# Forward sweep of a two-direction state-space scan: mask and exponent products regrouped, y finished in PSUM and stored by accumulating transfers

**Profiler page.** How to read it: one execution, slowest core, us unless ns; L and a number is a source line. 1 busy time by engine, 2 the same in 40 slices (tenths; PEclk the granted TensorE clock), 3 DMA queues, 4 the chain that set the end, 5 groups by cost and what they waited for, 6 DMA issues and landing times. The chain is left out here.

```text
span 2827.7 us, 32173 instructions
## 1 busy us (share of the span) xinstructions
PE 2672.9 (95%) x12390; PEld 2146.4 (76%) x12390; DVE 1658.7 (59%) x2219; ACT 608.1 (22%) x871; POOL 988.0 (35%) x515
## 2 busy tenths in 40 slices
PE   8889999999999999987888999989989999999997
PEld 5778777778888888866775776578767888888885
DVE  6887555756556665676747986953475222222247
ACT  4222242311110011133232104632131110001111
POOL 2122225554333343541212432012645333333353
PEclk9999999999999999998999999999989999999998
DMA  3111132223222332221001343241322111111122
GB/s 139 39 51 45 51 142 82 97 82 98 97 89 91 102 96 96 97 101 61 31 30 38 112 127 112 99 177 45 116 93 90 53 45 47 50 52 45 52 69 102
DMA packets 88484, 228.88 MB, mean 81 GB/s; under 512 B 27520, under 2 KB 30720, under 8 KB 88384
## 3 DMA queue, kind: packets, MB, share of 16 engines
q1 hardware_dynamic: 52384, 172.81, 18.3%
q10 hardware_dynamic: 36000, 54.69, 6.1%
HBM read 197.98 MB, written 28.31 MB: 80 GB/s over the span
## 5 line engine op out<-in xcount | busy, mean ns | idle before, releaser
L215 POOL CAST w_hi<-w_raw 128x1024 fp32r<-128x1024 f32 x254 | 289.0, 1138 | 1774.6 <-PE ps L228 1755.8
L224 PE MATMUL ps<-a_hi,w_hi 128*128 128x512 f32 x2080 | 694.7, 402 | 47.3 <-PEq L2942 14.5
L217 POOL TENSOR_TENSOR w_lo<-w_raw,w_hi 128x1024 fp32r<-128x1024 f32 x254 | 696.0, 2740 | 20.3
L226 PE MATMUL ps<-a_lo,w_hi 128*128 128x512 f32 x2080 | 677.9, 393 | 0.0
L228 PE MATMUL ps<-a_hi,w_lo 128*128 128x512 f32 x2080 | 676.7, 393 | 0.0
L224 PEld LDWEIGHTS ps<-a_hi,w_hi 128*128 128x128 f32 x2080 | 391.4, 191 | 151.0 <-issue 58.3
L226 PEld LDWEIGHTS ps<-a_lo,w_hi 128*128 128x128 f32 x2080 | 396.1, 190 | 83.3
L228 PEld LDWEIGHTS ps<-a_hi,w_lo 128*128 128x128 f32 x2080 | 395.3, 190 | 84.3
L226 PE MATMUL ps<-g_b,w_hi 128*128 128x512 f32 x1216 | 412.6, 391 | 0.0
L224 PE MATMUL ps<-g_b,w_hi 128*128 128x512 f32 x1088 | 364.4, 392 | 11.2 <-DVE g_b L1806 11.2
L228 PE MATMUL ps<-g_b,w_lo 128*128 128x512 f32 x1088 | 362.1, 390 | 0.0
(11 more groups left out here) (459 smaller groups left out, 2682.2 us busy)
## 6 DMA issues: line engine op xcount, KB each, us to landing
w_raw<-in_wstream SPq DMA_DIRECT2D x254, 512.0 KB, 3.5
ada_w<-in_ada_w ACTq DMA_DIRECT2D x25, 512.0 KB, 3.5
ada_w_b<-in_ada_w ACTq DMA_DIRECT2D x25, 512.0 KB, 3.5
y_by_token<-y ACTq DMA_DIRECT2D x12, 512.0 KB, 3.3
x_res_b<-in_xT SPq DMA_DIRECT2D x2, 2048.0 KB, 11.2
x_block<-x_res_b SPq DMA_DIRECT2D x16, 256.0 KB, 3.0
z_rows<-ada_w ACTq DMA_DIRECT2D x8, 512.0 KB, 2.9
u_rows<-pad ACTq DMA_DIRECT2D x8, 512.0 KB, 4.2
```

The source lines that it names most:

```text
L215: pool.tensor_copy(k.w_hi[:, s, :], k.w_raw[:, s, :]).then_inc(k.w_high, 1)
L217: pool.tensor_tensor(k.w_lo[:, s, :], k.w_raw[:, s, :], k.w_hi[:, s, :].bitcast(F32), ALU.subtract).then_inc(k.w_split, 1)
L224: pe.matmul(o, w_hi, a_hi[:, c], start=first, stop=False)
L226: pe.matmul(o, w_hi, a_lo[:, c], start=False, stop=False)
```

**Old kernel.**

| what | value |
|---|---|
| median of 3 runs | 2826.25 us (2820.76 to 2831.7) |
| profiled execution, its own time | 2829.5 us |
| its span in the trace | 2827.7 us |
| mean granted TensorE clock | 0.976 |
| TensorE busy | 2672.9 us (95%) |
| VectorE busy | 1658.7 us (59%) |
| ScalarE busy | 608.1 us (22%) |
| GpSimd busy | 988.0 us (35%) |

**Computes.**

```python
def ssd_chunked(xs, dt, a, bm, cm, h0):
    acs = jnp.cumsum((dt * a).reshape(b, nc, CHUNK, g, r), axis=2)
    seg = acs[:, :, :, None] - acs[:, :, None, :]
    decay = jnp.exp(jnp.where(lower, seg, -jnp.inf))
    cb = jnp.einsum('bctgn,bcsgn->bctsg', cc, bc)
    y_diag = jnp.einsum('bctsgr,bcsgrp->bctgrp', cb[..., None] * decay, xdt)
    st = jnp.einsum('bcsgn,bcsgr,bcsgrp->bcgrpn', bc, jnp.exp(acs[:, :, -1:] - acs), xdt)
    # state from chunk to chunk: s * exp(acs[-1]) + st
    y_off = jnp.einsum('bctgn,bcgrpn,bctgr->bctgrp', cc, s_in, jnp.exp(acs))
    return y_diag + y_off, s_final

def bidir_ssd(...):
    return y_f + rev(y_b), s_f, s_b
```

**Change tried.** On TensorE a group's four mask products come first, then its four half-height products, with the two directions alternating; one signal follows per group. The second group's exponents stand between the two halves of the diagonal products, cb's products after them. VectorE scales the state's share of y in place in PSUM; the diagonal products accumulate on it. ScalarE copies the finished y out, and GpSimd stores it with a transfer that adds to y_tok; y_tok is no longer loaded in this sweep. ScalarE's moving tiles are made by halves.

```diff
         def _(sp):
             stream_load(sp, k, XBC_END + 4, UZ_END + 4)
             sp.wait_ge(s["z_out"], 16 * KT)
-            for i in range(NC):
...
-                sp.dma_start(y_of[i % 2], d.y_tok[i, :, :]).then_inc(y_in[i % 2], 16)
...
+            sp.wait_ge(s["d_out"], 16 * KT)
+            for i in range(SPLIT_EARLY):
+                if i:
                     sp.wait_ge(s["dlo"], i)
+                sp.dma_start(stage[:, :], d.u_scr[i, :, :]).then_inc(s["d_in"], 16)
...
         def _(pool):
             stream_split(pool, k, XBC_END + 2, UZ_END + 2)
+            pool.wait_ge(s["y_back"], 16 * NC)
+            for i in range(NC):
+                pool.wait_ge(s["y_ready"], NC + i + 1)
+                pool.dma_start(d.y_tok[i, :, :], y_of[i % 2], accum_op=ALU.add).then_inc(y_out[i % 2], 16)
...
-            def exponents(i):
-                pe.wait_ge(s["moving_ready"], i + 1)
-                for j in range(EXPS):
-                    g, r, use = j // 2, j % 2, EXPS * i + j
-                    if use >= 2:
-                        pe.wait_ge(s["e_ready"], use - 1)
...
-                    for out in outs:
-                        pe.matmul(out, ident_r, bc(masks[r], 1, HPG // 2), start=True, stop=False)
-                    for b, out in enumerate(outs):
-                        at = g * HPG + b * HPG // 2
-                        ins = pe.matmul(out, v.l_rows[rows, here(i)], moving[rows, at:at + HPG // 2, :], start=False, stop=True)
-                    ins.then_inc(s["d_done"], 1)
+            def exponents(i, g):
+                pe.wait_ge(s["moving_ready"], NGRP * i + g + 1)
+                out = [[k.ps[:, 2 * r + b, :].rearrange("p (h t) -> p h t", t=P) for b in range(2)] for r in range(2)]
+                for r in range(2):
+                    if i or g:
+                        pe.wait_ge(s["e_ready"], EXPS * i + 2 * g + r - 1)
...
+                    for b in range(2):
+                        pe.matmul(out[r][b], ident_r, bc(masks[r], 1, HPG // 2), start=True, stop=False)
+                for b in range(2):
+                    at = g * HPG + b * HPG // 2
+                    for r in range(2):
+                        rows = slice(r * P // 2, (r + 1) * P // 2)
+                        ins = pe.matmul(out[r][b], v.l_rows[rows, here(i)], moving[rows, at:at + HPG // 2, :], start=False, stop=True)
+                ins.then_inc(s["d_done"], 1)
...
                 if i + 1 < NC:
-                    exponents(i + 1)
-                    products_cb(i + 1)
+                    exponents(i + 1, 0)
                 pe.wait_ge(s["fore_ready"], i + 1)
                 for h in range(SSM_HEADS):
...
                     ins = pe.matmul(Xf[y_at][:, h * HDIM:(h + 1) * HDIM], weights[g][:, cols],
-                                    v.tok[:, i, VAL + h * HDIM:VAL + (h + 1) * HDIM], start=True, stop=True)
+                                    v.tok[:, i, VAL + h * HDIM:VAL + (h + 1) * HDIM], start=False, stop=True,
+                                    skip_group_check=True)
+                    if h == HPG - 1 and i + 1 < NC:
+                        exponents(i + 1, 1)
                 ins.then_inc(s["diag_done"], 1)
+                if i + 1 < NC:
+                    products_cb(i + 1)
...
+            def copy_out(i):
+                act.wait_ge(s["diag_done"], i + 1)
...
+                act.activation(y_of[i % 2], Xf[(i + 1) % 2], ACT.Copy).then_inc(s["y_ready"], 1)
+
+            for g in range(NGRP):
+                exps(0, g)
+                make_moving(1, g)
             copy_cb(0)
-            make_moving(1)
             for i in range(NC):
                 if i + 1 < NC:
-                    exps(i + 1)
+                    exps(i + 1, 0)
+                    if i + 2 < NC:
+                        make_moving(i + 2, 0)
+                    exps(i + 1, 1)
                     copy_cb(i + 1)
-                    if i + 2 < NC:
-                        make_moving(i + 2)
+                copy_out(i)
+                if i + 2 < NC:
+                    make_moving(i + 2, 1)
                 if i < SPLIT_EARLY:
                     act.wait_ge(s["d_in"], 16 * (i + 1))
                     act.activation(v.a_hi[:, i, :], stage[:, :], ACT.Copy).then_inc(s["dhi"], 1)
-                act.wait_ge(s["y_ready"], NC + i + 1)
-                act.dma_start(d.y_tok[i, :, :], y_of[i % 2]).then_inc(y_out[i % 2], 16)
...
-            def last_sum(i):
-                dve.wait_ge(s["diag_done"], i + 1)
-                dve.wait_ge(s["fore_added"], i + 1)
-                tt(y_of[i % 2], y_of[i % 2], Xf[(i + 1) % 2], ALU.add).then_inc(s["y_ready"], 1)
+            def low_part(i):
...
             for i in range(NC):
                 add_decays(i)
                 if i:
-                    last_sum(i - 1)
+                    low_part(i - 1)
                 dve.wait_ge(s["cb_ready"], i + 1)
...
-                tt(heads(fore_tmp), heads(Xf[(i + 1) % 2]), per_head(v.e_acs, i, 0), ALU.mult).then_inc(s["fore_ready"], 1)
-                dve.wait_ge(y_in[i % 2], 16 * (i // 2 + 1))
-                dve.wait_ge(s["fore_ready"], i + 1)
-                tt(y_of[i % 2], y_of[i % 2], fore_tmp, ALU.add).then_inc(s["fore_added"], 1)
+                y = heads(Xf[(i + 1) % 2])
+                tt(y, y, per_head(v.e_acs, i, 0), ALU.mult).then_inc(s["fore_ready"], 1)
```

More of the change, by code:

```diff
@@ L2359, in phase5 @@
         pooled = c_pad[:, :, EDGE:EDGE + GRID_W]
-        fore_tmp, cb = pad[:, 0:SEQ], pad[:, SEQ:SEQ + NGRP * P].rearrange("p (g t) -> p g t", g=NGRP)
+        cb = pad[:, SEQ:SEQ + NGRP * P].rearrange("p (g t) -> p g t", g=NGRP)
         y_odd = over("y_odd5", KT - 3)[:, :]
@@ L2367, in phase5 @@
         stage = k.ada_w
-        s = signals(nc, ctx, "p5", "chain xw_ready moving_ready d_done e_ready e_sum w_ready cb_done cb_ready off_done fore_ready fore_added "
-                                   "st_done state_ready diag_done y_ready y_back y_out0 y_out1 y_in0 y_in1 z_out d_out "
+        s = signals(nc, ctx, "p5", "chain xw_ready moving_ready d_done e_ready e_sum w_ready cb_done cb_ready off_done fore_ready "
+                                   "st_done state_ready diag_done y_ready y_back y_out0 y_out1 z_out d_out "
                                    "d_in dhi dlo x_done x_free0 x_free1 cleared area_in pooled")
         x_free = [s["x_free0"], s["x_free1"]]
-        y_in, y_out = [s["y_in0"], s["y_in1"]], [s["y_out0"], s["y_out1"]]
+        y_out = [s["y_out0"], s["y_out1"]]
         X, Xf = aux(k)
@@ L2397, in _ @@
             sp.wait_ge(s["z_out"], 16 * KT)
-            for i in range(NC):
[L2399 to L2404, removed]
-                sp.dma_start(y_of[i % 2], d.y_tok[i, :, :]).then_inc(y_in[i % 2], 16)
-                if i < SPLIT_EARLY:
-                    sp.wait_ge(s["d_out"], 16 * KT)
+            sp.wait_ge(s["d_out"], 16 * KT)
+            for i in range(SPLIT_EARLY):
+                if i:
                     sp.wait_ge(s["dlo"], i)
-                    sp.dma_start(stage[:, :], d.u_scr[i, :, :]).then_inc(s["d_in"], 16)
+                sp.dma_start(stage[:, :], d.u_scr[i, :, :]).then_inc(s["d_in"], 16)
         @block.gpsimd
@@ L2415, in _ @@
             stream_split(pool, k, XBC_END + 2, UZ_END + 2)
+            pool.wait_ge(s["y_back"], 16 * NC)
+            for i in range(NC):
+                pool.wait_ge(s["y_ready"], NC + i + 1)
+                pool.dma_start(d.y_tok[i, :, :], y_of[i % 2], accum_op=ALU.add).then_inc(y_out[i % 2], 16)
+            for q in range(2):
+                pool.wait_ge(y_out[q], 16 * NC // 2)
         @block.tensor
@@ L2453, in here @@
                 return slice(i * P, (i + 1) * P)
-            def exponents(i):
-                pe.wait_ge(s["moving_ready"], i + 1)
-                for j in range(EXPS):
-                    g, r, use = j // 2, j % 2, EXPS * i + j
-                    if use >= 2:
-                        pe.wait_ge(s["e_ready"], use - 1)
-                    if i and j == 0:
-                        pe.wait_ge(s["cb_ready"], i)
-                    rows = slice(r * P // 2, (r + 1) * P // 2)
-                    outs = [k.ps[:, 2 * r + b, :].rearrange("p (h t) -> p h t", t=P) for b in range(2)]
-                    for out in outs:
-                        pe.matmul(out, ident_r, bc(masks[r], 1, HPG // 2), start=True, stop=False)
-                    for b, out in enumerate(outs):
-                        at = g * HPG + b * HPG // 2
-                        ins = pe.matmul(out, v.l_rows[rows, here(i)], moving[rows, at:at + HPG // 2, :], start=False, stop=True)
-                    ins.then_inc(s["d_done"], 1)
+            def exponents(i, g):
[4 more added lines that the diff above has]
+                        pe.wait_ge(s["e_ready"], EXPS * i + 2 * g + r - 1)
+                    if i and g == 0 and r == 0:
+                        pe.wait_ge(s["cb_ready"], i)
+                    for b in range(2):
[6 more added lines that the diff above has]
```

(52 more changed lines are left out.)

**Forecast.** The prediction took a 15.7 us chain through a_hi and the low part to bound five chunks: +12, then -1.7 (one period), +1 (start), -2.5 (last chunk), about +1.5 (last store); sum +10, 2836 us, range 2818 to 2847.

**Outcome.** Run time went up by 0.87%.

The changed kernel takes 2850.32 us (median of 4 runs, 2847.35 to 2854.88) against 2828.97 us of the kernel before, measured beside it: the ratio of the two over all runs is 1.0087, 95% interval 1.0072 to 1.0102 (the two medians alone give 1.0075). It is slower by 0.9%, where about 0.35% was forecast with a range that ended at 2847.

A forecast was written before the change was run, and what follows sets the result against it.

The forecast's parts named there:

- a chain through a_hi and the low part, of 15.7 us: Forward sweep, from one second-group exponents' end to the next: cb, copies, a_hi, low part, weights, scaling, diagonal products, exponents; 15.7 us.
- Five chunks at +2.4 us, +12: Forward sweep, the five chunks the 15.7 us chain holds for: each +2.4 us over 13.3 us, together +12 us.
- One period without a low part falls to TensorE's own 11.6 us, -1.7: Forward sweep, the one period without a low part: bounded by TensorE's sum of about 11.6 us, -1.7 us.
- Sum +10 us: Whole kernel: all terms of the forecast added up, +10 us, giving 2836 us.
- The start, +1: Start of the forward sweep: ScalarE's moving work comes ahead of cb, +1 us.
- the last chunk, -2.5: Last chunk of the forward sweep: it loses the final sum's wait, -2.5 us.
- The last store, issued by GpSimd and accumulating, delays the stage's end by 1.5 us: End of the stage: the last store, now from GpSimd and accumulating, delays it by about 1.5 us, an estimate.
- A group's exponents take 1.7 us instead of 2.6: TensorE, per group: four masks in a row and half-height products side by side take about 1.7 us, an estimate.
- The strongest way to the other side: Forward sweep: a_hi copied early enough that VectorE's low part doesn't wait; all periods at TensorE's 11.6 us, about 2814 us.

**Why the prediction had the side right and the size wrong.**

The main cause of the slowdown is TensorE's clock, which the prediction left out. The changed kernel leaves TensorE idle for up to 4.3 us per chunk, and behind such a gap the granted clock was at its lower level: in five of the seven periods from one scaling of y to the next the mean was 0.50 to 0.88, where it had been 1.00 in all of them. When the idle was filled with repeated products and nothing else was changed, the clock stayed at 1.00 from the first scaling on and the time fell from 2850.3 to 2832.4 us (from 21.4 to 7.5 us above the kernel before, measured beside each), in spite of 17 us more of products (40 matmuls at 0.43 us). Between the first and the last scaling of y 119.6 us became 99.0 us. So about 20.6 of the 23.9 us that the steady part of the sweep lost are the clock's, and 3.3 us are what the change costs there at full clock.

The prediction's 2836 us lay on the right side of 2826, but it gave a loss of more than 0.5% only a chance of 0.30 and "within 0.5%" 0.55. Point by point:

- *The loop is closed by a chain through a_hi and the low part, of 15.7 us* (the terms given add up to 15.6). Right, and nearly exact: at full clock it measured 15.41 us (16.0 in the first period). With the low part moved behind the next chunk's weighing, the chain was gone, and the kernel took 2810.7 us against 2824.9 us of before. This is the root of the trouble, as without the wait there is no idle.
- *Five chunks at +2.4 us, +12.* Too high for the chain itself: at full clock the five periods with a low part took 77.6 us against 71.4 us before, +6.2. The forecast set 15.7 against 13.3 us five times, but in the trace of before the first of the five took 17.28 us and the other four 13.5 on average. So four of them became 1.9 us longer each (15.4), and the first 1.3 us shorter (16.0).
- *One period without a low part falls to TensorE's own 11.6 us, -1.7.* There are two, and they took 11.7 and 12.6 us before. At full clock they took 10.4 and 11.0 us, 2.9 us less together. In the changed kernel the first of them took 15.9 us, at a clock of 0.50.
- *Sum +10 us.* This is the step that failed. It priced every TensorE row at the full clock of the trace of before, while the chain that it described leaves TensorE without work for over a quarter of each period: 15.7 us of chain against 11.6 us of work. Those 4 us were in the prediction's own numbers, and the range had no case for what follows from them: 20.6 us.
- *The start, +1, and the last chunk, -2.5.* The start took 2.9 us more (12.86 against 9.95 us), at a granted clock of 0.73 against 1.00. At the last chunk nothing was gained: from its scaling of y to the issue of the last store it took 6.63 us against 6.34 before.
- *The last store, issued by GpSimd and accumulating, delays the stage's end by 1.5 us.* Right: from its issue to the next phase's first ScalarE work it took 7.12 us against 5.65, +1.5. GpSimd's issue takes 0.88 us against 0.33 us on ScalarE, and the accumulating transfer lands 5.3 us after its issue, against 2.6 us for the plain one.
- *A group's exponents take 1.7 us instead of 2.6.* Right: from the first mask to the next work it is 1.77 us at full clock. The four half-height products take 0.66 us to the next start, as long as two of them took before, so the two directions do run side by side. The Trainium skill, page "TensorE: Matmul & The Clock Gate", part 3 on packing small matmuls, states that matmuls whose operands lie in different row groups of the array overlap; the trace agrees, with four products in the 0.66 us of two.
- *The strongest way to the other side: a low part that doesn't wait gives TensorE's 11.6 us per period and 2814 us.* That is what the moved low part did: 11.03 us and 2810.7 us.

That the sum without the clock comes near is in part luck: with TensorE's idle filled, the kernel is 7.5 us slower than before where +10 was forecast, but the chain was put 6 us too high, while the start was put 2 us too low and the last chunk was given 2.5 us that it didn't save.

Side-by-side products and accumulating transfers are in both kernels just told of, the one with the low part moved and the one with its idle filled, and from the first scaling of y on both kept a clock of 0.99 or more; so in the steady part neither of the two brings it down. The start is another matter: in all three kernels with the new order its clock was 0.73, and in both with the old order 1.00. No run separates there what the order does from what the waits in it do. The grouping itself is good: with the low part out of the way in both, the kernel with the change took 2810.7 us and the one without 2819.5 us.

What stays open is how small the idle must be for the clock to stay up; no run varied it in steps. Waits of 0.87 us, one per period, left it at 1.00 in the kernel with filled idle; in the start it fell though no wait of TensorE there was longer than 1.25 us.

**What to carry to other kernels.**

When a reordering shortens an engine's work, follow the whole loop once round: what stood off the critical chain (here a 1.2 us side job that waits for another engine) may now stand in it, and moving it a few operations later took the kernel from 2850.3 to 2810.7 us. If the forecast leaves TensorE waiting for microseconds in each turn, price its rows at the lower clock as well and put that case into the range. A cheap test for it is to give TensorE useless work in the gap: if the kernel gets faster, the clock was the cost.

**What the hardware showed.**

- The clock fell inside the gap of 4.31 us and stayed down far behind it. The stretches are the first and the second half of the gap, and what followed (the clock is the third number from the end):

```profile
1754.14:1756.30 2.16, 0.00 (x0) 0.00 (x0) 2.16 (x3) 0.09 (x1) 0.00 (x0) 1.00 0.96 193
1756.30:1758.45 2.15, 0.00 (x1) 0.01 (x1) 2.15 (x3) 2.15 (x4) 0.00 (x0) 0.55 0.59 200
1758.45:1772.85 14.40, 14.40 (x48) 10.85 (x49) 5.78 (x5) 7.12 (x18) 0.87 (x1) 0.50 0.05 5
```

- Behind it the same sixteen 64-column products took 3.68 us instead of 2.00, and four half-height products 1.22 instead of 0.74 us. The weight loads of the products with 512 columns that started at 1770.30 and 1771.15 us still came 0.85 us apart, and those from 1773.66 us on 0.43 us apart: for more than 14 us after its restart at 1758.45 TensorE ran at the lower level.
- The loss goes up and down by turns, periods of 20.5 and 16.9 us: a chunk done at the low clock leaves TensorE less time to wait, so the next gap is 2.3 us instead of 4.3. Behind the shorter gap the clock is still 0.94 for 1.6 us and then 0.54 for only 3.5 us (1780.60 to 1784.09 us); then the gap is 4.3 us again. PE's rows of the kernel after show two such turns (the first diagonal products behind each gap, and their time):

```profile
1778.98 2.39 PE L2498 MATMUL ps<-tok 128*128 128x64 f32 x16 [2.30 <-DVE ps L2709]
...
1795.92 3.67 PE L2498 MATMUL ps<-tok 128*128 128x64 f32 x16 [4.30 <-DVE ps L2709]
...
1816.45 2.33 PE L2498 MATMUL ps<-tok 128*128 128x64 f32 x16 [2.25 <-DVE ps L2709]
...
1833.40 3.68 PE L2498 MATMUL ps<-tok 128*128 128x64 f32 x16 [4.30 <-DVE ps L2709]
```

- The Trainium skill, page "TensorE: Matmul & The Clock Gate", part 1 on the clock gate, describes two levels, 1.2 GHz for an idle array and 2.4 GHz for a busy one. The rows agree: a 512-column product of the state starts every 0.43 us at the higher and every 0.85 us at the lower, where the granted clock is 0.50, and the means of 0.60 and 0.88 are mixtures of the two over a period.
- In the start the clock fell behind short waits. The first mask products came after 1.16 us of idle and took 1.16 us; those of the second group came after 1.21 us more and took 1.65 us, and the clock of the 4.2 us from 1735.40 us on was 0.52:

```profile
1731.33 1.65 PE L2464 MATMUL ps<-scan_square 128*128 128x512 f32 x4 [1.21 <-ACT big L2574]
```

- Repeating a product cost nothing in time, as it filled a wait: 40 more matmuls of 0.43 us each, and 18 us less for the kernel.
